# Expert weights two rows to a partition, 64 slots in layer 0, and projections ahead of the time steps

## The edit

Gate and up weights are loaded with two neighbouring rows (4 KB) to a partition, and the token rows are stored in the same order of rows, by the copy that writes `xn_tok`; the branch for all tokens turns them back into `xnT`. Layer 0 gets 64 slots an expert (two strips), layer 1 keeps 96. In layer 1's mixer the projections of group 0 run ahead of the transposes of the time steps, the masks `causal` and `pick` have a semaphore of their own that is waited for in group 1, and the time-step matmul starts with the first chunk of `xnT`. Four more pieces of `y_slots` are filled with zeros at the start.

```diff
-CAP = 96
-ST = CAP // 32
+CAP = (64, 96)
+ST = tuple(c // 32 for c in CAP)
...
     def route_act(act, own, l):
-                own.step_to(act.copy(xn_tok[0:n, t, 512 * (i % 2):512 * (i % 2) + 512], moved_in(i)[0:n, :]),
+                own.step_to(act.copy(xn_tok[0:n, t, 512 * (i % 2):512 * (i % 2) + 512].rearrange("p (b i q) -> p b i q", b=2, i=2),
+                                     moved_in(i)[0:n, :].rearrange("p (b q i) -> p b i q", b=2, i=2)),
...
     def few_pe(pe, l):
+            E, cap, strips, base = N_EXPERTS * l, CAP[l], ST[l], ST_BEFORE[l]
...
-                    for s in range(ST):
+                    for s in range(strips):
                         down(e - 1, 1 - e % 2, s)
                 if e < N_EXPERTS:
-                    gate_up(e, e % 2, 1)
-                    gate_up(e, e % 2, 2)
+                    for s in range(1, strips):
+                        gate_up(e, e % 2, s)
...
     def few_act(act, l):
-                act.dma_start(x_rows[0:CAP, par, :], x_dram[CAP * e:CAP * e + CAP, :]).then_inc(sem(f"x{par}_rows"), 16)
+                act.dma_start(x_rows[0:cap, par, :], x_dram[cap * e:cap * e + cap, :]).then_inc(sem(f"x{par}_rows"), 16)
...
     def moe_pe(pe, l):
-            with pe.If(n <= CAP):
+            with pe.If(n <= CAP[l]):
                 few_pe(pe, l)
             with pe.Else():
+                turn_back_pe(pe, l)
                 gate_rows_pe(pe, l)
                 experts_pe(pe, l)
...
     def expert_piece(sp, l, e, par, q):
-            load_slot(sp, 3 * par + q, w)
+            s = 3 * par + q
+            if q == 2:
+                load_slot(sp, s, w)
+            else:
+                sp.dma_start(ring[:, s, :].rearrange("p (b i n) -> p b i n", b=4, i=2),
+                             w.rearrange("(b p i) n -> p b i n", b=4, i=2)).then_inc(sem(f"slot{s}_loaded"), 16)
...
     def odd_setup_pe(pe):
-            pe.wait_ge(sem("xn_ready"), XN_BEFORE[2] + KC)
-            pe.wait_ge(sem("odd_consts"), ODD_CONSTS + 16)
+            pe.wait_ge(sem("odd_consts"), ODD_CONSTS)
             for k in range(KC):
+                pe.wait_ge(sem("xn_ready"), XN_BEFORE[2] + k + 1)
                 mm = pe.matmul(bank[5][H, 0:NT], w_dt[:, k, :], xnT[:, k, 0:NT], start=(k == 0), stop=(k == KC - 1))
...
     def odd_setup_act(act, own, take):
             own.step_to(act.activation(dt_l[H], dt_w[H], ACT.Ln), sem("dt_scalar"), 3)
+            take(0, 0, 0)
+            take(0, 0, 1)
...
             act.dma_start(el_dram, dt_w[H, 0:8]).then_inc(sem("rows_out"), 16)
+            take(0, 0, 2)
+            take(0, 0, 3)
...
+            take(0, 0, 4)
+            take(0, 0, 5)
...
     def odd_groups_pe(pe):
                 if project:
                     proj(g, par, 3)
+                if g == 0:
+                    odd_turn_pe(pe)
...
-            pe.wait_ge(sem("dt_scalar"), 5)
             over_groups(turn)
...
-            for n in range(11, 14):
+            for n in range(7, 14):
                 sp.dma_start(y_dram[P * n:P * n + P, :], cat_flat[:, 0:D_MODEL]).then_inc(sem("x_loaded"), 16)
```

More of the change, by code:

```diff
@@ L39 @@
 N_SLOTS = 6
-CAP = 96
-ST = CAP // 32
+CAP = (64, 96)
+ST = tuple(c // 32 for c in CAP)
+ST_MOST = max(ST)
+ST_BEFORE = (0, ST[0] * 16)
 X_ROWS = 14 * P
@@ L86, in shape_constants @@
                masks=masks, before=before, causal=ok, earlier=np.triu(np.ones((P, P)), 1),
-               number=(CAP * np.arange(N_EXPERTS) + 1)[None, :].repeat(P, 0), ident=np.eye(P), ones=np.ones((P, P)))
+               number=np.concatenate([c * np.arange(N_EXPERTS) + 1 for c in CAP])[None, :].repeat(P, 0), ident=np.eye(P), ones=np.ones((P, P)))
     return {k: np.ascontiguousarray(v).astype(f) for k, v in out.items()}
@@ L153, in build @@
         eps = sb("eps", [P, 1])
-        earlier, number = sb("earlier", [P, P]), sb("number", [P, N_EXPERTS])
+        earlier, number = sb("earlier", [P, P]), sb("number", [P, 2 * N_EXPERTS])
         most, route_i = sb("most", [P, 1]), sb("route_i", [1, 1], I32)
@@ L390, in even_proj_act @@
                                                   bias=eps[:, :], scale=1.0 / HD), sem("qk_roots"), i + 1)
-            act.wait_ge(sem("x_loaded"), 80 + 16 * 17)
+            act.wait_ge(sem("x_loaded"), 80 + 16 * 21)
             for c in range(8):
@@ L1149, in build @@
         x_rows = part(3072, 2, D_MODEL)
[L1150 to L1153, removed]
+        x_in_of = [(part(5120, KC, c, of=arena), part(5888, KC, c, of=arena)) for c in CAP]
+        sil_s, hid_s = part(6656, ST_MOST, P), (part(7040, ST_MOST, P), part(15550, ST_MOST, P))
+        hid_t = part(7424, ST_MOST, P)
+        y_rows = part(7808, 2, ST_MOST, 256)
+        UP_STEPS = ((1, 4), (1, 2, 4))
+        DOWN_STEPS = ((4, 8), (3, 6, 8))
         y_pick = part(9400, 2, 3, D_MODEL)
-        MOVES = 6
+        MOVES = 6 + 6
         HT = N_EXPERTS + 6
@@ L1281, in route_dve @@
             step(dve.tensor_tensor(place, bank[1][:, 0:48].rearrange("p (t e) -> p t e", t=3),
-                                   number[:, :].unsqueeze(1).to_broadcast([P, 3, 16]), ALU.add))
+                                   number[:, 16 * l:16 * l + 16].unsqueeze(1).to_broadcast([P, 3, 16]), ALU.add))
             own.step_to(dve.tensor_copy(route_i[:, 0:1], most[0:1, 0:1]), sem("route_step"), 5 * l + 4)
@@ L1311, in build, with turn_back_pe, turn_back_act @@
         UP, DN = FC * N_EXPERTS, KC * N_EXPERTS
+        def turn_back_pe(pe, l):
+            pe.wait_ge(sem("moved_taken"), MOVES * l + 6)
+            for i, (c, cols, n) in enumerate(PIECES):
+                t, half = i // 2, i % 2
+                to_bank(pe, l, 6 + i)
+                for j in range(4):
+                    at = P * (4 * half + j)
+                    mm = pe.transpose(moved_in(i)[:, P * j:P * j + n], xn_tok[0:n, t, at:at + P], ident[0:n, 0:n])
+                mm.then_inc(sem("moved"), 1)
+        def turn_back_act(act, l):
+            for i, (c, cols, n) in enumerate(PIECES):
+                act.wait_ge(sem("moved"), MOVES * l + 6 + i + 1)
+                act.copy(xnT[:, c, cols], moved_in(i)[:, :].rearrange("p (c n) -> p c n", c=4)[:, :, 0:n])\
+                    .then_inc(sem("moved_taken"), 1)
         def experts_pe(pe, l):
@@ L1392, in few_pe @@
         def few_pe(pe, l):
-            E = N_EXPERTS * l
+            E, cap, strips, base = N_EXPERTS * l, CAP[l], ST[l], ST_BEFORE[l]
+            x_in = x_in_of[l]
             def turn_x(e, par):
@@ L1402, in turn_x @@
                     for c in range(4):
-                        mm = pe.transpose(bank[half][:, CAP * c:CAP * c + CAP], x_rows[0:CAP, par, P * (4 * half + c):P * (4 * half + c) + P],
-                                          ident[0:CAP, 0:CAP])
+                        mm = pe.transpose(bank[half][:, cap * c:cap * c + cap], x_rows[0:cap, par, P * (4 * half + c):P * (4 * half + c) + P],
+                                          ident[0:cap, 0:cap])
                     mm.then_inc(sem("xs_turned"), 1)
@@ L1412, in gate_up @@
                     pe.wait_ge(sem("gu_done"), UP * l + e + 1)
-                wait_pos(pe, "hid_done", UP * l + (ST * (e - 1) + s + 1 if e else 0))
+                wait_pos(pe, "hid_done", UP * l + (strips * (e - 1) + s + 1 if e else 0))
                 w = ring[:, 3 * par:3 * par + 2, :].rearrange("p q (k n) -> p q k n", k=KC)
@@ L1418, in gate_up @@
                                        w[:, :, k, P * p:P * p + P], start=(k == 0), stop=(k == KC - 1))
-                        if k == KC - 1 and (p == 3 or (s == 2 and p == 2)):
+                        if k == KC - 1 and (p == 3 or (s == strips - 1 and p >= strips - 1)):
                             mm.then_inc(sem("gu_ready"), 1)
@@ L1423, in turn_hidden @@
                 wait_pos(pe, "hid_t_set", E + e)
-                for s in range(ST):
-                    pe.wait_ge(sem("hid_done"), UP * l + ST * e + s + 1)
+                for s in range(strips):
+                    pe.wait_ge(sem("hid_done"), UP * l + strips * e + s + 1)
                     mm = pe.transpose(bank[5][:, P * s:P * s + P], hid_s[e % 2][:, s, :], ident[:, :])
@@ L1432, in down @@
                     pe.wait_ge(sem("hid_t_set"), E + e + 1)
-                n = ST * (E + e) + s
+                n = base + strips * e + s
                 wait_pos(pe, ["y_taken_a", "y_taken_d"][n % 2], n // 2)
@@ L1438, in down @@
                                        slot_f[3 * par + 2][:, f, 256 * c:256 * c + 256], start=(f == 0), stop=(f == FC - 1))
-                        if f == FC - 1 and c >= (1 if s < 2 else 2):
+                        if f == FC - 1 and c >= (0 if strips == 2 else 1 if s < 2 else 2):
                             mm.then_inc(sem("down_done"), 1)
-            pe.wait_ge(sem("moved_taken"), MOVES * (l + 1))
+            pe.wait_ge(sem("moved_taken"), MOVES * l + 6)
             turn_x(0, 0)
@@ L1464, in few_pe @@
             pe.sem_inc(sem("gate_turned"), 1)
+            pe.sem_inc(sem("moved"), 6)
```

(93 more changed lines are left out.)

3 lines of the change are left out of this document (removed).

## What the kernel has to compute

```
# hier_moe, for every token t
gi    = argmax(t @ w_rg)                          # one of 4 groups
top_i = the 2 best of that group's 4 experts      # gate = normalised weights
h     = silu(einsum('nd,edf->nef', t, w_g)) * einsum('nd,edf->nef', t, w_u)
out   = einsum('nef,efd->nd', h * gate, w_d)      # w_g, w_u: [16,1024,512], w_d: [16,512,1024]

# odd_mixer (layer 1)
z, xbc, dt = split(xn @ w_in)
xc = silu(causal_conv(xbc));  xs, bm, cm = split(xc)
dt = softplus(dt + dt_bias);  a = -exp(a_log)
y  = scan of the state over chunks, with decays exp(cumsum(dt * a))
```

## Where the time went without the edit

| | us |
|---|---|
| median of 3 runs | 1767.26 (1764.02 to 1769.31) |
| profiled execution, its own time | 1768.38 |
| its span in the profile | 1766.7 |
| TensorE (PE) busy | 1527.1 (86%) |
| VectorE (DVE) busy | 611.9 (35%) |
| ScalarE (ACT) busy | 399.5 (23%) |

### One profiled run, no edit

The page is one execution under the profiler, slowest core; times in us unless marked ns, Lnnn a source line. Parts: engine busy times, 40 slices in busy tenths (PEclk is TensorE's granted clock), DMA queues, the critical chain, the costliest instruction groups (busy, mean ns, idle before and its releaser), DMA issues. The chain is left out here.

```text
span 1766.7 us, 36071 instructions
## 1 busy us (share of the span) xinstructions
PE 1527.1 (86%) x15115; PEld 1036.3 (59%) x15115; DVE 611.9 (35%) x1503; ACT 399.5 (23%) x1001; POOL 111.0 (6%) x187
## 2 busy tenths in 40 slices
PE   6999878888879589899984799999979859899995
PEld 3435655555557456667653467666647636666664
DVE  2240264544530311111113477788750221111112
ACT  1011254544540110011011234333330111001001
POOL 0002012222220100000002000000000010000001
PEclk9999898988889689999995899999969869999997
DMA  9285157867581569999985136654540469999983
GB/s 329 97 319 173 60 159 250 258 221 238 173 323 77 196 225 380 387 383 362 388 288 134 57 103 185 188 145 142 169 147 0 167 227 378 386 380 371 375 336 109
DMA packets 233395, 410.02 MB, mean 232 GB/s; under 512 B 14568, under 2 KB 103385, under 8 KB 233177
## 3 DMA queue, kind: packets, MB, share of 16 engines
q1 hardware_dynamic: 195952, 331.11, 53.3%
q0 software_dynamic: 14880, 48.98, 8.2%
q10 hardware_dynamic: 22396, 27.54, 5.2%
HBM read 365.95 MB, written 41.64 MB: 231 GB/s over the span
## 5 line engine op out<-in xcount | busy, mean ns | idle before, releaser
L1417 PE MATMUL bank<-ring,arena 128*32 128x256 f32 x6144 | 352.5, 386 | 34.7 <-issue 32.9
L1417 PEld LDWEIGHTS bank<-ring,arena 128*32 128x32 f32 x6144 | 239.5, 112 | 140.2 <-issue 53.0
L1933 PE MATMUL bank<-xnT,ring 128*128 128x320 f32 x768 | 217.7, 438 | 0.6 <-ACT catT L1875 0.6
L1933 PEld LDWEIGHTS bank<-xnT,ring 128*128 128x128 f32 x768 | 143.8, 192 | 63.2 <-issue 8.8
L1437 PE MATMUL bank<-ring,arena 128*32 128x256 f32 x3072 | 172.4, 380 | 5.3 <-issue 2.9
L1536 DVE TENSOR_TENSOR arena<-arena,bank 128x128 f32<-128x128 f32 x96 | 27.7, 289 | 384.8 <-ACT arena L1481 384.8
L1437 PEld LDWEIGHTS bank<-ring,arena 128*32 128x32 f32 x3072 | 116.6, 110 | 51.7 <-issue 10.4
L829 PE MATMUL bank<-ident,ring 128*128 128x128 f32 x512 | 90.3, 325 | 27.7 <-DVE arena L1047 11.1
L1481 ACT ACTIVATE arena<-bank 128x128 f32<-128x128 f32 x96 | 26.7, 278 | 371.9 <-PE bank L1417 371.9
L337 PE MATMUL bank<-ring,xnT 128*128 128x512 f32 x224 | 98.0, 595 | 0.0
L829 PEld LDWEIGHTS bank<-ident,ring 128*128 128x128 f32 x512 | 65.6, 162 | 48.4 <-DVE ring L1005 16.5
(11 more groups left out here) (359 smaller groups left out, 1815.9 us busy)
## 6 DMA issues: line engine op xcount, KB each, us to landing
ring<-in_w_expert_down SPq DMA_DIRECT2D x32, 2048.0 KB, 13.3
ring<-in_w_expert_gate SPq DMA_DIRECT2D x32, 2048.0 KB, 12.9
ring<-in_w_expert_up SPq DMA_DIRECT2D x32, 2048.0 KB, 19.0
ring<-in_cache_k SPq DMA_DIRECT2D x128, 256.0 KB, 3.4
ring<-in_cache_v POOLq DMA_DIRECT2D x128, 256.0 KB, 4.4
ring<-in_w_in_even SPq DMA_DIRECT2D x9, 2048.0 KB, 14.0
ring<-in_w_in_odd SPq DMA_DIRECT2D x16, 1024.0 KB, 10.1
arena<-x_slots ACTq DMA_DIRECT2D x32, 384.0 KB, 7.1
```

The costliest lines, as they stand in the source:

```text
L1417: mm = pe.matmul(bank[2 + s][pair_rows(p), 0:256].rearrange("p (q n) -> p q n", q=2), x_in[par][:, k, 32 * s:32 * s + 32], w[:, :, k, P * ...
L1933: mm = pe.matmul(bank[c % 3][:, 0:NT], w[:, k, P * (c % 4):P * (c % 4) + P], xnT[:, k, 0:NT], start=(k == 0), stop=(k == KC - 1))
```

## Measured

New time over old: 0.9687, so faster.

The changed kernel takes 1710.24 us (1708.20 to 1721.05, 4 runs) beside 1768.28 us (1764.02 to 1770.72): ratio 0.9687, 95% interval 0.9651 to 0.9723. Measured once more on the chip of the last two experiments it took 1714.37 us beside 1764.33: 0.9715 (0.9673 to 0.9756). The forecast was 1713 us.

A forecast was written before the change was run, and what follows sets the result against it. DMA was taken to bound both expert stages. Savings of 9 us (layer 1's experts), 29 (layer 0's experts) and 18 (time steps), less 2 for zero fills, sum to 54: forecast 1713 us, range 1693 to 1738.

The forecast's parts named there:

- 29 us for layer 0's experts: Layer 0's expert stage: 22 us from 1.55 us times 14 experts, plus about 7 from a strip less.
- 9 for layer 1's: Layer 1's expert stage, three strips kept: longer packets give about 9 us over 14 loaded experts.
- 18 for the time steps: Layer 1's mixer: projections ahead and no wait for the masks save 18 us, transposes still to be done.
- 2 lost to zero fills: Start of the kernel: four more zero fills of 0.5 MB cost 0 to 5 us, taken as 2.
- the projections' start as 966 or 967 us: Layer 1's mixer: the first projections begin near 966 or 967 us, instead of at 986.45.
- DMA the only bound of the expert stages: Both expert stages: DMA saturated at a share of 1.04, 18.5 us an expert, TensorE about 17.2 of it.
- the third strip at 7 us, at the two ends: Layer 0's experts: a strip less at a buffer's first release and at the end adds about 7 us.
- the transfers, which had been put at 11: Layer 0's queue of token rows and results, 2.5 us an expert: a third less saves 0.8 us each.
- 11.5 us an expert: Layer 0's experts: TensorE's work falls to about 11.5 us an expert, so DMA stays the bound.
- 0.75 us an expert: Gate and up loads at about 413 instead of 386 GB/s save 0.37 us of 5.4 each.
- a lower clock in TensorE's new pauses: Layer 0's experts: a clock that falls in the new pauses could take back part of the gain; no size given.
- The forecast's other danger: Layer 0: an expert over 64 tokens sends the stage to the all-token branch, 59 us an expert, time about 2,380 us.

The follow-up runs named there:

- the last two experiments: The changed kernel again, unaltered, beside the kernel before: ratio 0.9715; and the kernel before with only layer 1's mixer changed (plus zero fills): ratio 0.9893.

## Looking back

### Why the prediction was right, and which of its terms were not

The forecast was 1713 us and the time 1710.24, in a sum whose terms missed in both directions: 29 us for layer 0's experts (22.8 in the profiles), 9 for layer 1's (7.0), 18 for the time steps (22.7), and 2 lost to zero fills (too small to be seen in a stretch that varies by 12.5 us). That the sum came within 3 us is in part luck: two terms too large and one too small nearly cancel. Another 5.6 us that the profile of the changed kernel shows lie in the attention ahead of all this, which no part of the change reaches; that stretch ended anywhere between 580.5 and 593.0 us in eight profiles. Measured again, the changed kernel took 1714.37 us, 50 less than before.

The main cause of the gain, 50 to 58 us, is thus not one part. Two weigh about the same: in layer 1's mixer TensorE no longer stands still while the other engines work out the time steps (22.7 us with the earlier start of their matmul), and layer 0's experts multiply, read and store 64 slots instead of 96 (20.6 us, by putting 96 back alone; 18 to 19 between kernels with rows of 2 KB). The longer weight rows follow with 5.0 us in layer 0 and 6.3 in layer 1, by putting rows of 2 KB back alone. These make 52 to 55 us; the two profiles lie 51.9 apart without the attention.

**The time steps.** The forecast read that TensorE had little to do for 20.5 us and that the projections needed none of what it waited for. That held: with the old order alone put back, the projections began 20.02 us after the time-step matmul instead of 6.02, and 14.8 us were lost. The other 7 us are the start of that matmul, which came 18.04 us after the norm's sums and now comes 10.97 us after them, since it no longer waits for the masks (a wait of 7.89 us before) and for the last chunk. With only the mixer changed, the stretch lost 20.5 us and the time 17. The forecast's 18 us came from counting the projections' start as 966 or 967 us; shifted to the same norm, it came at 964.9, and the transposes that it charged took 0.7 us, not 2.

**64 slots.** The forecast made DMA the only bound of the expert stages, and so priced the third strip at 7 us, at the two ends. That step failed. With the transfers of 96 slots kept and two strips computed, the stage (from its first expert matmul to the next norm's sums) took 7.8 us more than with 64 slots, and with three strips computed 12.8 us more still: the strip is worth more than the transfers, which had been put at 11. TensorE, which was to fall to 11.5 us an expert, was busy for 13.5 (149.03 us in the eleven steps from 660 to 854 us). Two things were overlooked. First, at the start of the stage the DMA queue is empty and TensorE sets when it fills again. The DMA view of the kernel before, 590 to 640 us, ends in zeros:

```profile
GB/s 377 388 387 387 390 383 369 67 7 0 0 0 0 0 0 0 0 380 354 249 282 364 321 148 10 298 285 36 0 229 105 0 0 0 180 134 13 0 0 0
```

Its first matmul and its first three loads of gate weights in the stage:

```profile
626.14 4.94 PE L1417 MATMUL bank<-ring,arena 128*32 128x256 f32 x64 [0.81 <-DVE arena L1532]
...
639.17 0.38 SPq L219 DMA_DIRECT2D ring<-in_w_expert_gate  x1
...
656.18 0.37 SPq L219 DMA_DIRECT2D ring<-in_w_expert_gate  x1
...
674.30 0.39 SPq L219 DMA_DIRECT2D ring<-in_w_expert_gate  x1
```

The same in the changed kernel:

```profile
620.23 4.97 PE L1440 MATMUL bank<-ring,arena 128*32 128x256 f32 x64 [0.68 <-DVE arena L1559]
...
629.68 0.38 SPq L1696 DMA_DIRECT2D ring<-in_w_expert_gate  x1
...
641.38 0.37 SPq L1696 DMA_DIRECT2D ring<-in_w_expert_gate  x1
...
660.07 0.39 SPq L1696 DMA_DIRECT2D ring<-in_w_expert_gate  x1
```

The first load is issued 9.5 us after the first matmul instead of 13.0, the second after 21.2 instead of 30.0, and the third after 39.8 instead of 48.2: some 8 us at the start alone, or 6, since the third came after 41.8 and 42.0 us in two more profiles with the same expert stage. That it is the strip shows in the two kernels that move 96 slots in rows of 4 KB, with three strips computed, then with two:

```profile
634.94 6.13 PE L1440 MATMUL bank<-ring,arena 128*32 128x256 f32 x64 [0.81 <-DVE arena L1559]
...
683.15 0.39 SPq L1696 DMA_DIRECT2D ring<-in_w_expert_gate  x1
```

```profile
623.54 5.91 PE L1440 MATMUL bank<-ring,arena 128*32 128x256 f32 x64 [0.81 <-DVE arena L1559]
...
665.21 0.39 SPq L1698 DMA_DIRECT2D ring<-in_w_expert_gate  x1
```

The third load follows the first matmul after 48.2 and after 41.7 us: 6.5 of the 12.8 us. Second, with equal transfers the step itself, from one expert's gate load to the next's, is 18.60 us with three strips and 18.05 with two, which over eleven steps is nearly all the rest, 6.1 us. TensorE waits only 1.2 us an expert with three strips and 4.5 with two; that this little slack is the reason is argued, not shown. Over the eleven steps DMA moved 387 GB/s with three strips computed and 393 with two. The windows (busy us of PE, PEld, DVE, ACT, POOL; clock; DMA share; GB/s) of the kernel that computes three strips and of the one that computes two, in this order:

```profile
683.00:888.00 205.00, 190.78 (x3303) 133.44 (x3307) 27.66 (x72) 21.01 (x62) 0.00 (x0) 0.99 1.02 387
```

```profile
665.00:864.00 199.00, 148.74 (x2222) 96.35 (x2222) 20.85 (x56) 15.72 (x45) 0.00 (x0) 0.88 1.02 393
```

So a DMA share of 1.02 or more does not say that TensorE is free.

**Longer packets.** The forecast took the fastest stretches of the DMA rate for the down weights, whose rows were 4 KB already, and expected gate and up to reach them. They did: with rows of 4 KB the stretches at 383 to 390 GB/s rose to about 412, and with rows of 2 KB put back they returned. The Trainium skill, page "DMA: Bandwidth & Descriptors", section "Specifications", gives 512 B as the least transfer for the full rate; the trace disagrees, since rows of 2 KB and of 4 KB lie apart by some 6% here. The size failed: 0.75 us an expert was expected from the rates, and the step of layer 0 fell by 0.39 to 0.55 us (from 18.03 to between 17.48 and 17.64 in three profiles), that of layer 1 by 0.18 to 0.39 (from 18.75 to between 18.36 and 18.57 in five). For layer 1 the forecast took 9 us, where 14 experts at 0.75 would be 10.5; its stretch gained 7.0. In layer 1 TensorE with its three strips leaves less room for it: in layer 0 too, with 96 slots and three strips, the step fell only from 18.78 and 18.91 to 18.60. What takes the rest in layer 0, where TensorE waits 4 us an expert, no run here isolates.

**The clock.** The forecast feared a lower clock in TensorE's new pauses. It came: over the eleven steps the granted clock was 0.89 in the changed kernel, and 0.99 in the kernel before (674 to 881 us). In the timeline of the changed kernel the first strip after a pause and the second strip of the same expert:

```profile
680.69 5.35 PE L1440 MATMUL bank<-ring,arena 128*32 128x256 f32 x64 [3.75 <-issue]
...
690.58 3.66 PE L1440 MATMUL bank<-ring,arena 128*32 128x256 f32 x64
```

The same 64 records take 5.35 us after 3.75 us of waiting, at a mean granted clock of 0.68, and 3.66 us later on, at 1.00, its upper level of 2.4 GHz. The Trainium skill, page "TensorE: Matmul & The Clock Gate", section "Part 1: The HAM clock gate (the "warmup" mystery)", says that the throttled clock is the default and that activity releases it; the trace agrees with that, by these two rows. The 1.7 us are less than the pause of 3.75 us ahead of them, so they need not lengthen the step; no run held the clock at full, and what it cost is not shown. The forecast's other danger, an expert with more than 64 tokens in layer 0, did not come about: the stage ran the strips, not the branch for all tokens.

### What to carry to other kernels

Look at what fills an engine's wait: where TensorE stands still for a chain on other engines that the next matmuls don't need, putting those matmuls ahead gave back all but the chain's own few matmuls (14.8 us here, of the 22.7 of this part). A full DMA share over a stage does not make compute free: at the start, when the queue is empty, the first matmuls set when the first buffers come free, and here, with 1 us of slack an expert, compute lengthened the steps too; to part transfers from compute, keep one and drop the other. Compare rates between stretches with different row sizes before changing a layout, and expect only a part of the difference back.

### What was not expected of the hardware

- Loads with rows of 2 KB ran at 383 to 390 GB/s, with rows of 4 KB at about 412 (396 and 394 in windows of 40 us, against 384 and 383 before). The Trainium skill, page "DMA: Bandwidth & Descriptors", section "Why small descriptors are slow (HBM only)", gives a fixed cost of about 3 cycles a packet beside one for each 32 bytes; an estimate from that page is 67/64 against 131/128, 2.3%, and the trace shows about 6%.
- About when an expert's result rows, in pieces of 1 KB, are stored, the rate falls to 250 to 345 GB/s for 2 to 3 us, with weight rows of either size: in the changed kernel the stores are issued at 708.97 and 725.76 us, and the slow slices lie at 708.3 to 711.1 and 725.0 to 727.8. No run took the stores away, so that they are the cause is not shown.
- Executions of one kernel differ by about 1% here (1756.66 to 1777.16 us before the change, on the chips used) with no cause in the code: the end of the attention ahead of the experts varied by 12.5 us over eight profiles, in seven of which the code up to there is alike.
